# A decoder step on eight cores: dt's chain goes from the GLU pieces to the conformer pieces, closing norms' weights come as rows, constants are filled in on chip, token rows stand in two column halves

## The chip, the cores and the metric

The kernel runs on the 8 cores of one Trainium2 chip. Each core reads the whole stream of weights and works on its own tokens. Times are device microseconds (us) of the slowest core; the time of a kernel is the median of its runs.

## The reference

One layer of a hybrid decoder step, in float32, on a prompt of 256 tokens and on 8 sequences of 8 new tokens, with a model width of 2048:

```python
proj = rmsnorm(x, norm_pre_mix) @ w_in           # columns: z | xBC | dt | glu
xbc = silu(causal_depthwise_conv(xbc, 4 taps))   # xs, B, C
dt = softplus(dt_raw + dt_bias);  A = -exp(a_log)
y = ssd_scan(xs, dt, A, B, C, h0) + d_skip * xs  # 32 heads, 4 groups, state 128
ssd_out = group_rmsnorm(y * silu(z)) * ssd_norm_w
v = glu[:, :2048] * sigmoid(glu[:, 2048:])
conf_out = silu(layernorm(causal_depthwise_conv(v, 31 taps)))
mix = concat(ssd_out, conf_out) @ w_out
x = x + rmsnorm(mix) * norm_post_mix
x = x + rmsnorm(square(relu(rmsnorm(x) @ w_up)) @ w_down) * norm_post_mlp
```

The scan uses `cum = cumsum(dt * A)`, its exponentials, and `exp(cum_i - cum_j)` between pairs of tokens. So everything in it waits for dt. The outputs are the tokens and the new states.

## The kernel before

**The stream.** All large weights stand in one stream of 232 pieces of 128 x 2048 floats (1024 KB). SyncE issues them in order (L362 to L404), each into a slot of a ring. A list of slots with the range of pieces that each may serve (`RAW_SLOTS`, L91) gives every piece its slot and the piece that used it before. SyncE waits until TensorE has used that earlier piece (`used`, a count of finished pieces). The pieces are: 0 to 31 GLU; 32 to 39 four B tiles and four C quarters in turn; 40 to 87 the turns `XZZXZ` five times, `XZ`, `XCC` four times, `X`, and eight `C` (X: a tile of xs, Z: a quarter of a block of z, C: a quarter of a conformer block of `w_out`); 88 to 103 the SSD rows of `w_out`; 104 to 167 `w_up`; 168 to 231 `w_down`. The last X piece (`LAST_X`) is 79.

Seven slots serve pieces 21 to 40; more open as tiles of earlier stages end. The slot `BEFORE_SSD` lies on the tile `x_res`, the core's own 40 token rows, and serves no piece after 96: then the rows are read a second time into it (L483). Piece 88 takes the slot of piece 77, 89 that of 78, and 90 that of 79; 91 to 93 take slots that open when piece 79 has been used. From piece 100 on a piece takes the slot of the piece 13 or more before it.

**Three kinds of pieces on TensorE.** GLU, B and X pieces are split: ScalarE copies the piece to a rounded high part (`high`, L534), VectorE subtracts (`low`, L773), TensorE multiplies high by high, high by low, and low by high (L1204 to L1206, L1281 to L1283). High parts have five buffers for GLU pieces and two from piece 32 on, so a piece's `high` also waits for an earlier piece's use. Z, C and `w_up` pieces go straight into TensorE (`block_piece`, L1324), and so do the SSD rows and `w_down` (`row_piece`, L1337).

**dt's chain.** The order of the small work is written out by hand: each engine's program is a loop over pieces, with steps at given piece numbers. dt is projected after piece 14. Then, on TensorE: three small products that turn dt's columns into token rows (`dt_transposes`, L1237 to L1239) after piece 17; seven products that cumulate (`cumulate`, L1247) after 26; three products that make the pairwise sums (`segments`, L1264) after 29. On VectorE, the softplus series and its ends at pieces 20 to 25 (`dt_start` to `dt_windows`, L847 to L889) and `dt_weights` at 30. On ScalarE, exponentials at 18, 22, 29 (`edec`, L670) and 32 (`lmat`, L681). First user of the results: the scan, behind the last X piece.

**The conformer's convolution.** VectorE convolves 16 channel tiles (`conv`, L834 to L837), one at each piece number of `CONV_AT`.

**The closing norms.** After the SSD rows, and again after `w_down`, the 40 own rows stand in PSUM as four column blocks of 512. ScalarE squares each block (L723), VectorE multiplies each by the norm's weight (L1109), sums, and after a square root makes four scaled sums with the residual (L1130, L1163). The norm's weights are loaded for 40 rows each, as 40 equal rows (`post_mix`, L479, `post_mlp`, L492). SyncE stores the four blocks of the output (L407).

**The constants.** A table of 128 x 1184 floats is loaded in two parts: the identity first, the rest behind six pieces (L366).

Of the kernel before, what the change touches and what calls it, by code (L numbers as in the profile page):

```python
# [30 lines left out]
P = 128  # L31
# [29 lines left out]


# [22 lines left out]
ALWAYS, GLU, BEFORE_SSD = (0, Q_END), (0, Q_BC), (0, Q_SSD + 9)  # L85
# [5 lines left out]
RAW_SLOTS = 5 * [ALWAYS] + [BEFORE_SSD, AFTER_DT] + 2 * [AFTER_HI] + [AFTER_CONV, AFTER_LN] + 3 * [AFTER_X] + 2 * [FROM_SSD]  # L91
# [23 lines left out]
CONV_AT = (28, 32, 34, 36, 38, 40, 42, 44, 46, 47, 49, 51, 52, 54, 55, 56)  # L115
# [18 lines left out]
def build(nc, w_stream, w_dt, x_all, consts, cpar, xpar, hpar, npost, st_conf, st_conf_rows, st_xbc, st_ssm,  # L134
          y_out, v_out, scc_out, raw_out, hp_out, hs_out):
    with ExitStack() as ctx:
# [7 lines left out]
        def place(name, shape, dt=F32, at=None):  # L144
# [19 lines left out]
        eps_col = place("eps_col", [P, 1])  # L164

# [36 lines left out]
        tmp = place("tmp", [MINE, D], at=xs_at)  # L202
        post_mlp = place("post_mlp", [MINE, D], at=xs_at + D)
# [12 lines left out]
        squares = place("squares", [MINE, BLK], at=e_at + 1344)  # L216
# [22 lines left out]
        rmat = place("rmat", [MINE, HEADS, MINE], at=l_at + 1280)  # L239
        post_mix = place("post_mix", [MINE, D], at=l_at)  # L240
# [23 lines left out]
        post_mix_in, post_mlp_in, x_back_in = sem("post_mix_in"), sem("post_mlp_in"), sem("x_back_in")  # L264
# [3 lines left out]
        x_root, x_sum, eps_done, cst_rest_in = sem("x_root"), sem("x_sum"), sem("eps_done"), sem("cst_rest_in")  # L268
# [3 lines left out]
        pad_zero, tap_done = sem("pad_zero"), sem("tap_done")  # L272
# [7 lines left out]
        xe_done, xconv_done, xc_done, xc_trans, b_done, xe_zero, xs_trans = (  # L280
            sem("xe_done"), sem("xconv_done"), sem("xc_done"), sem("xc_trans"), sem("b_done"),
            sem("xe_zero"), sem("xs_trans"))
        cs_done, c_fold, c_raw, c_conv, c_silu, cb_mm, cbm_done, dtw_zero = (
            sem("cs_done"), sem("c_fold"), sem("c_raw"), sem("c_conv"), sem("c_silu"), sem("cb_mm"),
            sem("cbm_done"), sem("dtw_zero"))
# [17 lines left out]
        xn_norm, fold_done = sem("xn_norm"), sem("fold_done")  # L303
        xn_diag, xn_trans, xn_done, xn_zero = (
            sem("xn_diag"), sem("xn_trans"), sem("xn_done"), sem("xn_zero"))
# [9 lines left out]
        upto2 = cst[0:MINE, K_UPTO2:K_UPTO2 + MINE]  # L315

# [21 lines left out]
        CONF_BANK = (6, 7, 5, 0)  # L338

# [6 lines left out]

        def last_in(kind):

            return max(i for i in range(Q_END) if RAW_SLOTS[RAW_SLOT[i]] == kind)

# [6 lines left out]
        def _(sp):  # L357
# [142 lines left out]
        def _(act):  # L500
# [229 lines left out]
            for n in range(4):  # L730
                if n < 2:
                    act.wait_ge(mix_mm, 2)
                else:
                    act.wait_ge(used, Q_UP)
# [960 lines left out]
```

## Time and profile before

| | |
|---|---|
| median of 3 runs | 788.57 us (785.89 to 788.80) |
| the profiled execution, its own time | 789.55 us |
| its span on the slowest core (6) | 787.8 us; the other cores 779.2 to 786.6 us |
| TensorE busy | 638.6 us (81% of the span) |
| VectorE, ScalarE, GpSimd busy | 288.7, 203.2, 42.0 us |
| moved by DMA | 252.56 MB, mean 321 GB/s |

The profile is of one execution. A busy time is the union of an engine's instructions; a share of the span is an average over stages that have different limits. The chain of waits goes back from the last instruction to what released each step. TensorE's matmuls are pipelined, so the durations of neighbours overlap, and what a piece costs is read from the distance of the starts.

### The profile page before, as it was taken

How to read it: one execution, taken by the hardware profiler on the slowest of the kernel's cores; microseconds unless marked ns; L12 is line 12 of the kernel's file. 1: busy time of each engine (PE TensorE's matmuls, PEld its weight loads, DVE VectorE, ACT ScalarE, POOL GpSimd, SP SyncE). 2: the span in 40 equal slices, each digit the busy share in tenths (PEclk: the TensorE clock that was granted, in tenths of full speed). 3: DMA queues.
4: the chain of work that ended last, by engine and by line, in shares of the span. 5: the costliest groups of instructions: out<-in, count | busy, mean ns of one | idle time of the engine just before them, and what ended most of it. 6: DMA issues, size and time to landing. Idle time of an engine off the chain costs nothing.

```text
span 787.8 us, 7907 instructions; the slowest of 8 cores (779.2 to 787.8 us)
## 1 busy us (share of the span) xinstructions
PE 638.6 (81%) x3276; PEld 314.9 (40%) x3276; DVE 288.7 (37%) x382; ACT 203.2 (26%) x322; POOL 42.0 (5%) x74
## 2 busy tenths in 40 slices
PE   2889999999999999999979676777766665665665
PEld 1546665887777877442233222222211111111111
DVE  4779896989895542676030000000000000000002
ACT  4787765544333632121120000000000000000001
POOL 0103000100121000101000000000000000000000
PEclk9999989999999999999879999999999999999999
DMA  8999999799789999999999999999999999999994
GB/s 246 320 344 328 331 331 305 253 327 312 267 275 325 324 319 334 322 318 323 319 342 348 344 335 335 345 339 346 332 344 338 348 340 327 352 338 343 334 326 145
DMA packets 37646, 252.56 MB, mean 321 GB/s; under 512 B 4450, under 2 KB 4578, under 8 KB 7986
## 3 DMA queue, kind: packets, MB, share of 16 engines
q1 hardware_dynamic: 36074, 246.69, 93.8%
q0 software_dynamic: 1536, 5.37, 2.2%
q8 instruction: 26, 0.43, 0.2%
q14 instruction: 10, 0.08, 0.0%
HBM read 249.21 MB, written 3.01 MB: 320 GB/s over the span
## 4 chain that ended last, share of the span: by engine, by line
PE 47%; DMA 45%; DVE 4%; ACT 2%; issue 1%; SPq 1%; DVEq 0%; ACTq 0%
DMA raw<-in_w_stream 44%; PE ps L1324 11%; PE ps L1281 5%; PE ps L1282 5%; PE ps L1283 5%; PE ps L1337 4%; PE ps L1204 3%; PE ps L1206 3%; PE ps L1205 3%; DMA x_res<-in_x_all 1%; PE ps L1372 1%; ACT squares L723 1%; SPq L404 1%; DVE wlo L773 1%; PE ps L1369 1%
## 5 line engine op out<-in xcount | busy, mean ns | idle before, releaser
L1337 PE MATMUL ps<-raw,hid 128*40 128x512 f32 x512 | 127.9, 613 | 68.0 <-DMA raw<-in_w_stream 68.0
L1324 PE MATMUL ps<-raw,xn 128*64 128x512 f32 x512 | 123.4, 611 | 44.4 <-DMA raw<-in_w_stream 43.5
L773 DVE TENSOR_TENSOR wlo<-raw,whi 128x2048 fp32r<-128x2048 f32 x51 | 116.3, 2286 | 42.3 <-ACT whi L534 42.2
L534 ACT ACTIVATE whi<-raw 128x2048 fp32r<-128x2048 f32 x51 | 97.1, 1909 | 27.5 <-DMA raw<-in_w_stream 19.3
L1337 PEld LDWEIGHTS ps<-raw,hid 128*40 128x40 f32 x512 | 28.7, 118 | 166.3 <-DMA raw<-in_w_stream 85.7
L1281 PE MATMUL ps<-xhi,whi 128*128 128x264 f32 x320 | 93.0, 291 | 1.6 <-DVE wlo L773 1.6
L1282 PE MATMUL ps<-xlo,whi 128*128 128x264 f32 x320 | 91.0, 284 | 0.0
L1283 PE MATMUL ps<-xhi,wlo 128*128 128x264 f32 x320 | 90.8, 284 | 0.0
L1324 PEld LDWEIGHTS ps<-raw,xn 128*64 128x64 f32 x512 | 34.0, 138 | 121.3 <-DMA raw<-in_w_stream 52.9
L1158 DVE TENSOR_TENSOR hid<-hrelu 128x160 f32<-128x160 f32 x16 | 5.2, 325 | 187.6 <-ACT hrelu L750 187.6
L1109 DVE TENSOR_TENSOR tmp<-ps,post_mlp 40x512 f32<-40x512 f32 x4 | 2.8, 688 | 184.6 <-ACT squares L723 184.5
L1281 PEld LDWEIGHTS ps<-xhi,whi 128*128 128x128 f32 x320 | 60.5, 189 | 12.9 <-issue 10.8
L1282 PEld LDWEIGHTS ps<-xlo,whi 128*128 128x128 f32 x320 | 60.5, 189 | 0.0
L1283 PEld LDWEIGHTS ps<-xhi,wlo 128*128 128x128 f32 x320 | 60.3, 188 | 0.0
L723 ACT ACTIVATE squares<-ps 40x512 f32<-40x512 f32 x8 | 4.7, 592 | 203.4 <-PE ps L1337 202.9
L1204 PE MATMUL ps<-whi,xhi 128*70 128x512 f32 x128 | 54.2, 423 | 3.0 <-DVE xlo L808 1.6
L1205 PE MATMUL ps<-whi,xlo 128*70 128x512 f32 x128 | 53.0, 414 | 0.0
L1206 PE MATMUL ps<-wlo,xhi 128*70 128x512 f32 x128 | 52.8, 413 | 0.0
L750 ACT ACTIVATE hrelu<-ps 128x160 f32<-128x160 f32 x16 | 4.9, 304 | 142.5 <-PE ps L1555 142.5
L907 DVE SCALAR_TENSOR_TENSOR xacc<-xe,xp,xacc 128x267 f32<-128x267 f32 x60 | 29.8, 496 | 29.7 <-ACT xacc L574 28.2
L1324 PE MATMUL ps<-raw,xu 128*64 128x512 f32 x160 | 40.5, 615 | 0.0
L1324 PE MATMUL ps<-raw,conf 128*64 128x512 f32 x128 | 30.3, 600 | 0.0
(225 smaller groups left out, 573.2 us busy)
## 6 DMA issues: line engine op xcount, KB each, us to landing
raw<-in_w_stream SPq DMA_DIRECT2D x228, 1024.0 KB, 30.6
raw<-in_w_stream SPq DMA_DIRECT2D x16, 256.0 KB, 13.8
xt<-in_x_all SPq DMA_DIRECT2D x1, 1024.0 KB, 16.6
hst<-in_st_ssm POOLq DMA_DIRECT2D x4, 256.0 KB, 11.8
hs_out<-hs_new POOLq DMA_DIRECT2D x4, 256.0 KB, 8.2
hp_out<-hp_new POOLq DMA_DIRECT2D x4, 256.0 KB, 10.5
xt<-in_x_all SPq DMA_DIRECT2D x1, 768.0 KB, 6.9
cst<-in_consts SPq DMA_DIRECT2D x1, 528.0 KB, 24.3
```

Of the source, the lines that this page charges most:

```text
L534: act.activation(whi[HI_SLOT[i]][:], raw[s][:], ACT.Copy).then_inc(hi_done, 1)
L723: act.activation(squares[:], src, ACT.Square, accum_out=stat[0:MINE, col + n:col + n + 1]).then_inc(signal, 1)
L773: dve.tensor_tensor(wlo[s][:], raw[s][:], whi[HI_SLOT[i]][:].bitcast(F32), ALU.subtract).then_inc(low_done, 1)
L907: last = dve.scalar_tensor_tensor(out=out[:, 0:XOUT], in0=e[:, k:k + XOUT], scalar=xp[:, t, k:k + 1], in1=out[:, 0:XOUT], op0=ALU.mult, op ...
L1204: pe.matmul(out, xhi[:, k, GLU_AT:TOK], hi[:, cols], start=k == 0, stop=False)
L1205: pe.matmul(out, xlo[:, k, GLU_AT:TOK], hi[:, cols], start=False, stop=False)
L1206: last = pe.matmul(out, xhi[:, k, GLU_AT:TOK], lo[:, cols], start=False, stop=k == KT - 1)
L1281: pe.matmul(out, hi[:, cols], xhi[:, k, :], start=k == 0, stop=False)
L1282: pe.matmul(out, hi[:, cols], xlo[:, k, :], start=False, stop=False)
L1283: last = pe.matmul(out, lo[:, cols], xhi[:, k, :], start=False, stop=k == KT - 1)
L1324: last = pe.matmul(ps[at:at + TILE, bank, :], stands[:, k, :], w[:, n * BLK:(n + 1) * BLK], start=k < 2, stop=k >= KT - 2)
L1337: last = pe.matmul(ps[at:at + MINE, bank(n), :], stands[:, k, :], w[:, n * BLK:(n + 1) * BLK], start=first, stop=final)
```

## The change

dt's projection stays after piece 14; what follows it goes to pieces 69 to 79, among the conformer pieces. The convolution's steps are spread over that gap. The two rows of closing norm weights are loaded once each (8 KB), spread over the rows by four products with a row of ones on TensorE, and copied from PSUM by ScalarE. Four blocks of the constants are filled in by GpSimd. For the closing norms, column blocks 0 and 2 stand in rows 0 to 39 and blocks 1 and 3 in rows 64 to 103 (`PAIR` is 104), so each operation covers two blocks; the sums of the two halves are added by a product with `pair`. The own rows are read again into a tile of their own, `x_mine`, and the slot on `x_res` serves pieces to the end. The odd blocks of the output are stored from ScalarE's queue.

```diff
-RAW_SLOTS = 5 * [ALWAYS] + [BEFORE_SSD, AFTER_DT] + 2 * [AFTER_HI] + [AFTER_CONV, AFTER_LN] + 3 * [AFTER_X] + 2 * [FROM_SSD]
+RAW_SLOTS = 5 * [ALWAYS] + [AFTER_SCALE, AFTER_DT] + 2 * [AFTER_HI] + [AFTER_CONV, AFTER_LN] + 3 * [AFTER_X] + 2 * [FROM_SSD]
...
-CONV_AT = (28, 32, 34, 36, 38, 40, 42, 44, 46, 47, 49, 51, 52, 54, 55, 56)
+CONV_AT = (20, 25, 29, 32, 34, 36, 38, 40, 42, 44, 46, 48, 50, 52, 54, 56)
...
                 if i == 6:
-                    sp.dma_start(cst[:, K_AFTER:K_LEN], consts[:, K_AFTER:K_LEN]).then_inc(cst_rest_in, 16)
+                    for rows, first, end in ((P, K_AFTER, K_ONES), (MINE, K_UPTO2, K_OWN), (P, K_FOLDDT, K_LEN)):
+                        sp.dma_start(cst[0:rows, first:end], consts[0:rows, first:end]).then_inc(cst_rest_in, 16)
...
-            for n in range(4):
-                sp.wait_ge(out_done, n + 1)
-                sp.dma_start(y_out[:, n * BLK:(n + 1) * BLK], tmp[:, n * BLK:(n + 1) * BLK]).then_inc(y_stored, 16)
+            for b in range(2):
+                sp.wait_ge(out_done, b + 1)
+                sp.dma_start(two_blocks(y_out)[:, 0, b], tmp[0:MINE, b, :]).then_inc(y_stored, 16)
...
+            pool.memset(cst[:, K_ONES:K_ONES + P], 1.0)
+            pool.memset(cst[:, K_MEAN:K_MEAN + P], 1.0 / D).then_inc(pool_made, 1)
...
             pool.dma_start(hp_row[:], hpar).then_inc(hp_in, 16)
+            pool.wait_ge(x_square, 2)
+            for n, row in enumerate((TILE, 96)):
+                pool.dma_start(post_rows[row:row + 1, :], npost[0:1, n, :]).then_inc(post_in, 16)
             pool.dma_start(stc[:], st_conf).then_inc(stc_in, 16)
...
-            pool.dma_start(post_mix[:], npost[:, 0, :]).then_inc(post_mix_in, 16)
             store_states(3)
...
-            pool.dma_start(x_res[:], x_all[PRE:TOK, :]).then_inc(x_back_in, 16)
+            pool.wait_ge(g_trans, 3)
+            pool.memset(x_mine[OWN:TILE], 0.0).then_inc(rows_zero, 1)
+            pool.wait_ge(rows_zero, 1)
+            for a in range(2):
+                pool.dma_start(x_mine[TILE * a:TILE * a + MINE], two_blocks(x_all[PRE:TOK, :])[:, a]).then_inc(x_back_in, 16)
...
-            pool.dma_start(post_mlp[:], npost[:, 1, :]).then_inc(post_mlp_in, 16)
...
-                if i == 22:
+                if i == Q_XZ + 32:
+                    act.wait_ge(hp_in, 16)
+                    act.activation(hp_row[:, 1, :], hp_row[:, 1, :], ACT.Exp).then_inc(nega_done, 1)
                     act.wait_ge(dt_abs, 1)
                     act.activation(dtw[:, 2, :], dtw[:, 1, :], ACT.Exp, scale=-1.0).then_inc(dt_exp, 1)
-                if i == 29:
+                if i == Q_XZ + 38:
                     act.wait_ge(cum_mm, 1)
...
-                if i == 32:
-                    act.wait_ge(seg_mm, 1)
...
+                if i == LAST_X:
+                    act.wait_ge(seg_mm, 1)
...
+            def post_copy(n):
+                act.wait_ge(post_spread, n + 1)
+                act.activation(post[0:PAIR], ps[0:PAIR, 2:4, :], ACT.Copy).then_inc(post_copied, 1)
...
-                square_row(ps[at:at + MINE, n, :], n, 20, out_square)
-            mean_root(20, out_sum, out_root)
+                square_row(ps[0:PAIR, b, :], b, 20, out_square)
+            mean_root(20, 4, out_sum, out_root)
+            for b in range(2):
+                act.wait_ge(out_done, b + 1)
+                act.dma_start(two_blocks(y_out)[:, 1, b], tmp[TILE:PAIR, b, :]).then_inc(odd_stored, 16)
...
-                if i == 20:
+                if i == Q_XZ + 31:
                     dt_start()
-                if i == 23:
+                if i == Q_XZ + 33:
                     dt_series()
-                if i == 24:
+                if i == Q_XZ + 34:
                     dt_end()
-                if i == 25:
+                if i == Q_XZ + 35:
                     dt_windows()
-                if i == 30:
+                if i == Q_XZ + 39:
                     dt_weights()
...
+            dve.wait_ge(xe_done, GROUPS + KT)
+            dve.memset(ps[OWN:TILE, 1, :], 0.0).then_inc(tables_done, 1)
             group_inner(0)
...
-                dve.scalar_tensor_tensor(out=tmp[:, cols], in0=tmp[:, cols], scalar=r, in1=x_res[:, cols],
-                                         op0=ALU.mult, op1=ALU.add).then_inc(out_done, 1)
+            dve.wait_ge(post_copied, 2)
+            r = weighed_root(20, out_square, out_root)
+            for b in range(2):
+                dve.scalar_tensor_tensor(out=tmp[0:PAIR, b, :], in0=tmp[0:PAIR, b, :], scalar=r,
+                                         in1=x_mine[0:PAIR, b, :], op0=ALU.mult, op1=ALU.add).then_inc(out_done, 1)
...
-                if i == 17:
+                if i == Q_XZ + 29:
                     dt_transposes()
-                if i == 26:
+                if i == Q_XZ + 37:
                     cumulate()
-                if i == 29:
+                if i == Q_XZ + 38:
                     segments()
...
+            pe.wait_ge(post_in, 2 * 16)
+            pe.wait_ge(pool_made, 5)
+            spread_post(TILE)
             ssd_pieces(8, 16)
+
+            def sum_pair(bank, col, squared, summed):
+
+                for b in range(2):
+                    pe.wait_ge(squared, b + 1)
+                    last = pe.matmul(ps[0:PAIR, bank, 0:1], pair[0:PAIR, 0:PAIR], stat[0:PAIR, col + b:col + b + 1],
+                                     start=b == 0, stop=b == 1)
+                last.then_inc(summed, 1)
...
+                if i == Q_UP + 8:
+                    pe.wait_ge(x1_root, 1)
+                    pe.wait_ge(post_copied, 1)
+                    spread_post(96)
```

`Q_XZ` is 40, `Q_UP` is 104. With the new list of slots, pieces 100 and later take the slot of the piece one place earlier than before, up to the end.

**How the order moves, on TensorE.** Before, between GLU pieces 26 and 27 (`xhi`, `xlo` are the tokens' parts, `whi`, `wlo` the weights'), the seven products of `cumulate` stand alone:

```order
L1205 MATMUL ps<-whi_173,xlo 70x512
L1206 MATMUL ps<-wlo_157,xhi 70x512
L1247 MATMUL ps<-dtw,cst 128x32 x7
L1204 MATMUL ps<-whi_174,xhi 70x512
L1205 MATMUL ps<-whi_174,xlo 70x512
```

In the changed kernel, from the end of X piece 76 over C pieces 77 and 78 to the start of X piece 79:

```order
L1307 MATMUL ps<-xhi,wlo_167 128x264
L1347 MATMUL ps<-raw_152,conf 64x512 x4
L1271 MATMUL ps<-dtw,cst 128x32 x7
L1347 MATMUL ps<-raw_142,conf 64x512 x4
L1288 MATMUL ps<-rmat,cst 40x480 x2
L1288 MATMUL ps<-rmat,cst 40x320
L1305 MATMUL ps<-xhi,whi_175 128x264
```

`cumulate` (now L1271) and `segments` (now L1288) left the GLU pieces and stand around the last C piece ahead of the last X piece, with only that C piece between them.

**On ScalarE,** before, `edec` waits for `cumulate` between the high copies of GLU pieces 29 and 30:

```order
L534 ACTIVATE whi_176<-raw_143 128x2048
L670 ACT_TABLE_LOAD
L670 ACTIVATE edec<-ps 128x192
L534 ACTIVATE whi_172<-raw_144 128x2048
L534 ACTIVATE whi_173<-raw_145 128x2048
```

In the changed kernel, ahead of and behind the high copy of piece 79 (`whi_175<-raw_143`):

```order
L613 ACTIVATE xs<-xacc_98 128x8
L689 ACT_TABLE_LOAD
L689 ACTIVATE edec<-ps 128x192
L554 ACTIVATE whi_175<-raw_143 128x2048
L591 ACTIVATE xe_95<-ps 128x256
L592 ACTIVATE xe_95<-ps 128x8
L594 ACTIVATE xacc_97<-xe_95,xp 128x267
L707 ACTIVATE lmat<-ps 40x480 x2
L707 ACTIVATE lmat<-ps 40x320
```

`edec`, which waits for TensorE's `cumulate`, now stands directly ahead of the high copy that the last X piece needs; `lmat` stands behind it.

**On VectorE,** before, the series stands between the low parts (`wlo`) of GLU pieces 23 and 24, and its end between 24 and 25:

```order
L773 TENSOR_TENSOR wlo_160<-raw_144,whi_175 128x2048
L858 TENSOR_SCALAR dtw<-dtw 128x96
L859 RECIPROCAL dtw<-dtw 128x96
L860 TENSOR_TENSOR dtw<-dtw 128x96
L861 TENSOR_TENSOR dtw<-dtw 128x96
L862 TENSOR_SCALAR dtw<-dtw 128x96
L864 SCALAR_TENSOR_TENSOR dtw<-dtw 128x96 x4
L773 TENSOR_TENSOR wlo_161<-raw_145,whi_176 128x2048
```

In the changed kernel, at pieces 20 and 21, a convolution stands among the low parts:

```order
L803 TENSOR_TENSOR wlo_160<-raw_144,whi_174 128x2048
L864 TENSOR_TENSOR prod<-vx,cp 128x992
L865 TENSOR_TENSOR prod<-vx,cp 128x248
L867 TENSOR_REDUCE vc<-prod 128x40
L803 TENSOR_TENSOR wlo_164<-raw_148,whi_175 128x2048
```

Three convolutions now stand among the GLU pieces' low parts (at 20, 25 and 29) where one did, and dt's operations are gone from there.

## Rows read from the trace of the kernel before

**Rows 1.** Windows by stage: busy us and count of PE, PEld, DVE, ACT, POOL, clock, DMA share, GB/s.
```profile
54.00:130.00 76.00, 75.32 (x341) 47.45 (x342) 69.08 (x75) 52.77 (x45) 7.37 (x4) 0.92 0.99 331
130.00:250.00 120.00, 118.39 (x812) 90.79 (x811) 99.50 (x116) 52.02 (x97) 16.30 (x26) 0.99 0.88 290
250.00:317.00 67.00, 67.00 (x447) 49.26 (x446) 29.10 (x32) 28.61 (x50) 4.25 (x13) 0.99 0.99 325
317.00:385.00 68.00, 65.49 (x349) 25.03 (x348) 39.37 (x71) 11.37 (x26) 9.26 (x18) 0.99 1.00 317
385.00:770.00 385.00, 267.96 (x1168) 80.03 (x1164) 13.52 (x37) 20.64 (x50) 0.00 (x0) 0.97 1.00 340
```

**Rows 2.** Chain of waits in order of time: start, us, what.
```profile
425.02 5.75 PE ps L1324 x25
430.77 32.92 DMA raw<-in_w_stream
```

**Rows 3.** Tile raw, SyncE, window 311.0:312.0: the one issue, and its landing.
```profile
L400 SPq DMA_DIRECT2D raw<-in_w_stream x1: 328/328/328, 311.0 to 311.0; - x1
DMA to landing us min/median/max: 10.7/10.7/10.7
```

**Rows 4.** Chain of waits, GLU stage: dt's products, and GLU products beside them.
```profile
89.31 0.38 PE ps L1237 x2
...
90.16 0.42 PE ps L1204
...
117.35 0.26 PE ps L1205
...
117.87 1.77 PE ps L1247 x14
...
124.38 0.23 PE ps L1205
...
128.32 2.27 PE ps L1264 x6
```

**Rows 5.** Timelines of ScalarE and VectorE, 119 to 138 us; idle time before, releaser.
```profile
119.68 0.33 ACT L670 ACTIVATE edec<-ps 128x192 f32<-128x192 f32 x1 [2.68 <-PE ps L1247]
133.60 1.92 ACT L534 ACTIVATE whi<-raw 128x2048 fp32r<-128x2048 f32 x1 [8.08 <-PE ps L1206]
125.83 2.29 DVE L773 TENSOR_TENSOR wlo<-raw,whi 128x2048 fp32r<-128x2048 f32 x1
```

**Rows 6.** Windows 85:130, VectorE alone: on tile dtw, then on tile prod.
```profile
85.00:130.00 45.00, 7.35 (x25) 0.90 1.00 332
85.00:130.00 45.00, 2.94 (x3) 0.90 1.00 332
```

**Rows 7.** DMA issues by line: count, KB each, median us to landing.
```profile
cst<-in_consts SPq DMA_DIRECT2D x1, 528.0 KB, 24.3
post_mix<-in_npost POOLq DMA_DIRECT2D x1, 320.0 KB, 9.9
```

**Rows 8.** Timeline of TensorE: the two C pieces behind the last X piece.
```profile
318.26 3.65 PE L1324 MATMUL ps<-raw,conf 128*64 128x512 f32 x16
```

**Rows 9.** Tile raw, SyncE, window 143.0:144.2: the one issue.
```profile
L400 SPq DMA_DIRECT2D raw<-in_w_stream x1: 328/328/328, 144.0 to 144.0; - x1
```

**Rows 10.** Windows of one us behind that issue, columns as in Rows 1.
```profile
145.30:146.30 1.00, 1.00 (x8) 0.54 (x5) 1.00 (x1) 1.00 (x1) 0.00 (x0) 1.00 0.00 0
146.30:147.30 1.00, 1.00 (x10) 1.00 (x10) 0.96 (x3) 0.98 (x2) 0.00 (x0) 1.00 0.83 131
```

**Rows 11.** Timelines of the end: TensorE, ScalarE, VectorE.
```profile
773.71 7.00 PE L1337 MATMUL ps<-raw,hid 128*40 128x512 f32 x20 [0.56 <-DMA raw<-in_w_stream]
781.10 0.59 ACT L723 ACTIVATE squares<-ps 40x512 f32<-40x512 f32 x1
782.87 2.73 DVE L1163 SCALAR_TENSOR_TENSOR tmp<-tmp,stat,x_res 40x512 f32<-40x512 f32 x4
```

**Rows 12.** Timeline of GpSimd: its first wait.
```profile
14.38 0.72 POOL L413 DMA_DIRECT2D wdt<-in_w_dt  x1 [13.93 <-DVE xt L792]
```

More of the change, by code:

```diff
@@ L82 @@
 Q_TAIL = Q_END - 3
-ALWAYS, GLU, BEFORE_SSD = (0, Q_END), (0, Q_BC), (0, Q_SSD + 9)
+ALWAYS, GLU, AFTER_SCALE = (0, Q_END), (0, Q_BC), (2, Q_END)
 LAST_X = X_PIECES[-1]
@@ L164, in build @@
         eps_col = place("eps_col", [P, 1])
+        pair = place("pair", [P, P])
         raw_at = [top[0] + PW * s for s in range(4)]
@@ L201, in build @@
         gjunk = place("gjunk", [MINE, BLK], at=xs_at + 4 * TOK + BLK)
-        tmp = place("tmp", [MINE, D], at=xs_at)
-        post_mlp = place("post_mlp", [MINE, D], at=xs_at + D)
+        tmp = place("tmp", [P, 2, BLK], at=xs_at)
+        post = place("post", [P, 2, BLK], at=xs_at + 2 * BLK)
+        x_mine = place("x_mine", [P, 2, BLK], at=xs_at + 8 * TOK)
         e_at = xs_at + KT * TOK
@@ L215, in build @@
         hrelu = [place(f"hrelu{n}", [P, 4, MINE], at=e_at + 1024 + n * 160) for n in range(2)]
-        squares = place("squares", [MINE, BLK], at=e_at + 1344)
+        squares = place("squares", [P, BLK], at=e_at + 1344)
         diag = place("diag", [MINE, MINE], at=e_at + 1856)
@@ L426, in _ @@
                 last = pool.memset(xe[n][:, 0:XHALO], 0.0)
-            last.then_inc(xe_zero, 1)
+            last.then_inc(pad_zero, 1)
             def load_edge(j):
@@ L722, in square_row, with mean_root @@
                     act.wait_ge(signal, n)
-                act.activation(squares[:], src, ACT.Square, accum_out=stat[0:MINE, col + n:col + n + 1]
+                act.activation(squares[0:PAIR], src, ACT.Square, accum_out=stat[0:PAIR, col + n:col + n + 1]
                                ).then_inc(signal, 1)
-            def mean_root(col, summed, signal):
+            def mean_root(col, bank, summed, signal):
                 act.wait_ge(summed, 1)
-                root(stat[0:MINE, col + 5:col + 6], stat[0:MINE, col + 4:col + 5], 1.0 / D, signal)
-            for n in range(4):
-                if n < 2:
+                root(stat[0:PAIR, col + 5:col + 6], ps[0:PAIR, bank, 0:1], 1.0 / D, signal)
+            for b in range(2):
+                if b == 0:
                     act.wait_ge(mix_mm, 2)
@@ L1080, in _ @@
                     ln_center()
+                if i == Q_XZ + 28:
+                    for a in range(2):
+                        last = dve.tensor_copy(pair[:, TILE * a:TILE * (a + 1)], fold[:])
+                    last.then_inc(tables_done, 1)
                 if i == Q_XZ + 25:
@@ L1246, in total @@
                 def total(n, which, c, start=True, stop=True):
-                    return pe.matmul(ps[:, 7, 96 + n * HEADS:96 + (n + 1) * HEADS], cst[:, which:which + P], dta[c],
+                    rows = MINE if c == 2 else P
+                    return pe.matmul(ps[:, 3, 96 + n * HEADS:96 + (n + 1) * HEADS], cst[0:rows, which:which + P], dta[c][0:rows],
                                      start=start, stop=stop)
@@ L1441, in conf_folds, with spread_post @@
                     pe.matmul(ps[at:at + MINE, n // 2, :], fold[:, 0:MINE], conf_sum[n][:], start=False, stop=False)
+            def spread_post(row):
+                for n in range(4):
+                    at = TILE * (n % 2)
+                    last = pe.matmul(ps[at:at + TILE, 2 + n // 2, :], cst[row:row + 1, K_OWN:K_OWN + TILE],
+                                     post_rows[row:row + 1, n * BLK:(n + 1) * BLK], start=True, stop=True)
+                last.then_inc(post_spread, 1)
             for i in range(LAST_X + 1):
```

194 lines of the change are left out of this document (95 added, 99 removed).

## The prediction

> **What bounds the kernel now.** I read the windows by stage first, the chain of waits second, and then asked of each stage which wait ends last.
>
> From 54 to 317 us TensorE is busy 260.7 of 263 us [rows 1]: the GLU pieces, then the B, C, X and Z pieces. This stretch is as long as TensorE's work in it. The stream of weights is nearly full too up to 130 us (share 0.99, 331 GB/s), but from 130 to 250 us it moves only 290 GB/s, because SyncE has no free slot. At 340 GB/s, the rate of the last long stage, the 50 GB/s that are missing there are 120 x 50 / 340 = 17.6 us of lost transfer time.
>
> From 317 us on the DMA share is 1.00 to the end of the stream [rows 1]. TensorE lives on its backlog until 430.77 us; from there the chain of waits is all DMA [rows 2]. So the end is: the last byte of the stream, and then the closing norm. Work on TensorE counts only as far as it lets bytes move earlier, and a prefetch can't bank more than the ring has slots. The place where the two meet is the end of the last X piece, at 317.0 us. Piece 89 was issued at 311.0 and lands 10.7 us later, at 321.7 us [rows 3]; so at 317.0 there are still 4.7 us of transfers in the queue, and piece 90, whose slot is freed right then, finds the stream running.
>
> **dt's chain on TensorE.** What leaves the GLU pieces: the three transposing products, 90.16 - 89.31 = 0.85 us; the cumulation, 1.77; the segments, 2.27 [rows 4]. That is 4.89 us. Can the GLU pieces use it? The low part of piece 31, the last GLU piece, is done at 125.83 + 2.29 = 128.1 us, while TensorE reaches that piece only when it has finished piece 30, at 133.6 us, which is when ScalarE's wait for TensorE ends [rows 5]. There are 5.5 us of room. VectorE doesn't take them back: dt's operations there were 7.35 us, and the two convolutions that come in beside the one that stays cost 2 x 2.94 = 5.88 us [rows 6]. So the pieces behind the GLU stage end some 4.9 us earlier.
>
> The constants' second load shrinks from 528.0 KB [rows 7] to 64 + 40 + 18.5 = 122.5 KB, by the shapes in the diff. At 331 GB/s that is 1.25 us of stream ahead of the GLU pieces. Ends: 0, if TensorE's own start holds it up, and 1.25; I take 1.0, near the upper end, as the stream is full there. The Trainium skill (DMA: Bandwidth & Descriptors, Specifications) speaks against this edit: runs under 512 bytes don't reach line rate, and one of the three new loads has rows of 37 floats, 148 bytes; by it the 1.0 us would be nearly 0, and the sum 1.0 us smaller. No row shows such a load's price.
>
> What comes back: 0.85 us behind piece 69, 1.77 behind 77, 2.27 behind 78, ahead of the last X piece. A new wait comes with it. ScalarE's `edec` waits for the cumulation and stands ahead of the high copy of piece 79; behind it come that copy and VectorE's low part: 0.33 + 1.92 + 2.29 = 4.54 us [rows 5] and about 0.1 for the handoffs. TensorE covers it with C piece 78, 3.65 / 2 = 1.83 us [rows 8], and the segments, 2.27: 4.10 us. About 0.5 us stays as a wait, which delays the last X piece and all behind it on TensorE. Ends: 0, and 1.5 if table loads fall in between. The low part of piece 76 queues behind dt's series on VectorE, but has the whole of X piece 73 and two C pieces as cover.
>
> So piece 77 is used 4.9 + 1.0 - 0.85 = 5.05 us earlier, 78 3.3 us earlier, and the last X piece only 1.0 - 0.5 = 0.5 us earlier, at 316.5. Pieces 88 and 89 are issued earlier and land some 5.2 us earlier, 89 at 316.5. Then the queue is empty when piece 90's slot comes free. What a restart costs is shown by the one place where the stream ran dry: the issue at 144.0 us [rows 9] brings no byte for 2.3 us, until 146.3, and then they flow [rows 10]. With 2.4 us, 0.1 of it for SyncE's wait, the stream is on at 318.9, at the state that it had at 321.7 before. **Term 1: 2.8 us earlier.** Ends: 0, if the lead of 5 us is lost altogether, and 5.2, if the queue isn't empty yet. I take the middle value that the rows give.
>
> **The closing weights.** Two loads of 320 KB, in the stage from 317 to 385 us with its full stream, become two of 8 KB near the start: 624 KB, 0.639 MB, less. At that stage's 317 GB/s [rows 1, 7]: **term 2: 2.0 us earlier.** The second read of the own rows moves as many bytes as before. Ends: 1.9, at 340 GB/s, and 2.4, were these loads slower than their stage's mean by a fifth. The Trainium skill (DMA: Bandwidth & Descriptors, Why a DMA increments its semaphore by 16 and not by 1) says that a DMA uses as many engines, up to 16, as divide its outer dimension: for 40 rows that is 10. By it the ten would each carry 32 KB instead of 20, an estimate of 1.6 us a load and 3.3 us for both, and the sum would be 1.3 us larger. No row shows the engines of one load.
>
> **The end.** TensorE ends at 780.71 us; the fourth square starts at 781.10, because four squares run one after the other; then the scaled sums take 2.73 us for four blocks [rows 11]. Two operations over 104 rows do the work of four over 40: the sums take 1.37 us, 1.36 less; the second square can start as soon as TensorE ends, 0.35 less. A product of one column on TensorE takes the place of a VectorE sum; the nearest row is half of 0.38 us [rows 4], so about 0.1 more with handoffs. The stores go out on two queues, some 0.1 less. **Term 3: 1.7 us.** Ends 1.0 and 2.0.
>
> **What I cost at nothing.** GpSimd's fills run in its first 13.93 us of waiting [rows 12]. The two spreads of a weight row, four products of 512 columns each, cost TensorE a piece's 1.83 us each [rows 8], and ScalarE copies two banks, about 1.2 us; both lie between 375 and 430 us, where TensorE has a backlog and the end hangs on DMA. Without that cover they would cost 3.7 us. The zeroing of PSUM in the scan (under 0.7 us, a square's length and handoff) runs while TensorE makes the states. GpSimd's first loads now wait for the second token square; their users are pieces behind them. The slot that serves to the end, and from piece 100 an earlier slot for each: with the DMA share at 1.00 there, nothing. The closing norm in the middle gets shorter, under the stream.
>
> **Sum.** 2.8 + 2.0 + 1.7 = 6.5 us. The profiled execution took 789.55 us, 0.98 above the median of 788.57; 788.57 - 6.5 = 782.1 us.
>
> **Rivals.**
> - *The lead is lost.* The last X piece ends when it did, as dt's work comes back ahead of it; the slots of 90 to 93 open at the same time, and the stream starts there as late as before. Terms 2 and 3 alone: 788.57 - 3.7 = 784.9 us. For it: the products only move within a stretch that TensorE bounds. Against: the 4.7 us in the queue at 317 us, which would have been moved by then. Chance 0.22.
> - *The whole lead stays.* The stream, full from 250 us on (0.99), falls so little short that the queue is not empty at 316.5: 788.57 - (5.2 + 2.0 + 1.7) = 779.7 us; with the 10 engines 778.4. Chance 0.20.
> - *The clock makes it slower.* The GLU products follow each other every 0.26 us at 117 us and every 0.23 at 124 [rows 4]: granted clock 0.92 over 54 to 130 us, and 0.99 later [rows 1], with TensorE busy without a break in both. Of the two levels, 1.2 and 2.4 GHz, it is the higher one, cut in part of the stretch. If TensorE, with dt's small products gone, were granted the slower pace through to 317 us, each 10 us of it would cost 1.3 us of TensorE, and once the queue is empty all of that goes to the end. It is slower than before from 6.5 / 0.13 = 50 us more of it; over all of the 190 us from 130 on, 25 us: about 807 us. For it: the denser GLU stage. Against: 0.99 in a stage just as busy. Chance 0.05.
> - *Nothing at all*, each term being taken back by a new wait in the scan or at the piece 79: 788.6 us, chance 0.03.
>
> **How the numbers follow.** The forecast has 0.50. The range of 8 in 10 goes from the rival with the whole lead, with 1 us for the runs' spread, to the lost lead with term 2 and 3 at their low ends (785.7) and a wait of 1.5 us: 778.5 to 787.0 us. A difference of 0.5%, 3.9 us, is about what a measurement of this kernel can tell from no change: faster is below 784.6 us. The forecast, the whole lead, and a third of the lost lead fall there, less a tenth of the forecast for its spread: 0.72. Slower (over 792.5) 0.05, the same 0.23.
>
> **What would show it.** GLU: the low part's stall ahead of piece 32 comes near 133 us instead of 138. From 130 to 250 us the rate rises from 290 to about 304 GB/s (4.9 us of it). The last X piece ends near 316.5 us with a wait of about 0.5 us ahead of it, and the DMA share shows a gap of 2 to 3 us there. From there to the end of the stream all is 4.8 us earlier. The time from TensorE's last product to the end falls from 7.1 to about 5.4 us. Wrong would be: a last X piece later than 318 us, a stream without a gap at 317 us (then the gain is larger), or a gap as long as the lead.

## The result and the profile after

The changed kernel takes 784.63 us (median of 13 runs), the kernel before 788.68 us: a ratio of 0.995, 95% interval 0.9934 to 0.9966. That is 4.05 us less where 6.5 were forecast, inside the range, and on the bound of 0.5% itself. A second comparison gave 781.93 against 787.10 us, 0.9934 (0.9911 to 0.9958). Executions of these kernels come in two states, and the medians here and below count all runs, the ratios only those of the faster state. The profiled execution took 783.89 us, its span is 782.0 us on the slowest core.

The windows by stage of the changed kernel, columns as in [rows 1]:

```profile
54.00:130.00 76.00, 76.00 (x336) 48.13 (x335) 65.44 (x53) 46.88 (x36) 4.03 (x4) 0.90 1.00 338
130.00:250.00 120.00, 118.38 (x821) 90.52 (x819) 97.54 (x114) 51.02 (x99) 15.99 (x28) 1.00 0.90 303
250.00:317.00 67.00, 66.59 (x441) 50.22 (x440) 32.54 (x55) 32.57 (x54) 5.49 (x11) 0.97 0.92 302
317.00:385.00 68.00, 65.43 (x352) 25.14 (x352) 39.80 (x72) 12.39 (x27) 9.95 (x18) 1.00 0.96 306
385.00:770.00 385.00, 270.98 (x1204) 81.33 (x1202) 10.59 (x31) 18.66 (x43) 0.00 (x0) 0.99 1.00 341
```

From 130 to 250 us the rate rose from 290 to 303 GB/s, as forecast (304). But from 250 to 385 us it fell, from 325 to 302 and from 317 to 306 GB/s: what the stream won ahead of 250 us it lost behind it.

ScalarE's timeline at the end of the GLU pieces. The wait for TensorE that ended at 133.60 us [rows 5] ends at 128.01:

```profile
128.01 1.92 ACT L554 ACTIVATE whi<-raw 128x2048 fp32r<-128x2048 f32 x1 [7.92 <-PE ps L1230]
```

The last X piece, by the chain of waits (start, us, what). The cumulation holds `edec`, which holds the high copy, which holds the low part. The first line is the last product of the X piece before:

```profile
301.19 0.12 PE ps L1307
...
303.17 1.80 PE ps L1271 x14
...
305.00 0.02 ACT edec L689
...
305.23 1.91 ACT whi L554
...
307.16 2.30 DVE wlo L803
...
309.50 0.58 PE ps L1305
310.08 0.22 PE ps L1306
```

TensorE's timeline shows what of this is a wait, since C piece 78 and the segments cover most of it:

```profile
309.50 0.58 PE L1305 MATMUL ps<-xhi,whi 128*128 128x264 f32 x1 [0.41 <-DVE wlo L803]
```

0.41 us, forecast 0.5. The products behind it follow each other every 0.22 us, where those of the piece before did so every 0.12: this core's clock is at the lower of its two levels there, 1.2 and not 2.4 GHz (granted 0.50 from 310 to 312 us, in the windows below). ScalarE's copy of the piece's result shows the cost, first on this core, then on core 5, whose clock stayed up:

```profile
317.18 0.38 ACT L591 ACTIVATE xe<-ps 128x256 f32<-128x256 f32 x1 [4.88 <-PE ps L1307]
311.20 0.38 ACT L591 ACTIVATE xe<-ps 128x256 f32<-128x256 f32 x1 [3.32 <-PE ps L1307]
```

ScalarE sits 4.88 us instead of 3.32 in front of the same products: 1.56 us. Now the stream, in windows of this core around 314 us, columns as in [rows 1]:

```profile
310.00:312.00 2.00, 2.00 (x11) 2.00 (x10) 1.12 (x4) 1.97 (x4) 0.00 (x0) 0.50 0.91 336
312.00:314.00 2.00, 2.00 (x15) 2.00 (x14) 0.00 (x0) 0.30 (x2) 0.00 (x0) 0.76 0.58 246
314.00:316.00 2.00, 2.00 (x18) 2.00 (x18) 0.00 (x0) 0.00 (x0) 0.00 (x0) 1.00 0.00 0
316.00:318.00 2.00, 2.00 (x20) 1.97 (x19) 0.00 (x0) 0.79 (x3) 0.55 (x1) 1.00 0.03 8
...
319.00:319.50 0.50, 0.50 (x6) 0.15 (x4) 0.47 (x2) 0.25 (x1) 0.00 (x0) 1.00 0.00 0
319.50:320.00 0.50, 0.50 (x4) 0.14 (x2) 0.50 (x2) 0.02 (x1) 0.00 (x0) 1.00 0.47 147
```

The stream all but stands still from about 313.2 (0.58 of a window of 2 us) to 319.5 us; the last X piece opened the slots at 317.2. The forecast gap was 2 to 3 us. (On this core the X piece is one of those with the lower clock, which makes the gap longer than on most others.) Piece 89, the last ahead of it, was issued at 306.9 and its landing is posted 7.6 us later, at 314.5; in the kernel before it was 321.7 [rows 3].

The end, by the chain of waits:

```profile
767.15 8.90 PE ps L1360 x32
776.06 0.02 issue
776.08 0.70 ACT squares L748 x2
...
776.80 0.69 DVE tmp L1141
...
777.69 0.75 DVE tmp L1187
```

VectorE's timeline has the last sums, two operations now:

```profile
777.69 1.41 DVE L1187 SCALAR_TENSOR_TENSOR tmp<-tmp,stat,x_mine 104x512 f32<-104x512 f32 x2
```

From TensorE's last product to the end are 782.0 - 776.06 = 5.9 us, before 7.1, forecast 5.4. The sums take 1.41 us instead of 2.73 [rows 11], and the last square starts right behind TensorE, both as forecast; behind the last sum, though, the stores take 782.0 - 779.1 = 2.9 us, where they took 787.8 - 785.6 = 2.2.

### The profile page after: what moved, and what is told of

The parts are those of the page before. It is cut to its first block, busy times and chain, and to the rows that moved or that the text cites. A ratio compares the mean times of both kernels' runs of the same rounds, so it can differ in the third digit from the quotient of the medians.

```text
span 782.0 us, 7950 instructions; the slowest of 8 cores (775.8 to 782.0 us)
## 1 busy us (share of the span) xinstructions
PE 639.4 (82%) x3304; PEld 318.2 (41%) x3304; DVE 283.7 (36%) x374; ACT 200.0 (26%) x311; POOL 43.2 (6%) x84
## 4 chain that ended last, share of the span: by engine, by line
PE 48%; DMA 44%; DVE 4%; ACT 2%; issue 1%; SPq 0%; DVEq 0%; ACTq 0%
DMA raw<-in_w_stream 44%; PE ps L1347 10%; PE ps L1305 5%; PE ps L1306 5%; PE ps L1307 5%; PE ps L1360 5%; PE ps L1228 4%; PE ps L1230 4%; PE ps L1229 4%; DVE wlo L803 1%; PE ps L1393 1%; ACT whi L554 1%; PE ps L1390 1%; PE ps L1401 1%; PE ps L1420 0%
## 5 line engine op out<-in xcount | busy, mean ns | idle before, releaser
L1360 PE MATMUL ps<-raw,hid 128*40 128x512 f32 x512 | 123.9, 599 | 69.5 <-DMA raw<-in_w_stream 69.5
L1141 DVE TENSOR_TENSOR tmp<-ps,post 104x512 f32<-104x512 f32 x4 | 2.8, 691 | 200.3 <-ACT squares L748 200.3
L748 ACT ACTIVATE squares<-ps 104x512 f32<-104x512 f32 x4 | 2.4, 597 | 196.7 <-PE ps L1360 196.7
```

The source lines that it names most:

```text
L1360: last = pe.matmul(ps[at:at + MINE, bank(n), :], stands[:, k, :], w[:, n * BLK:(n + 1) * BLK], start=first, stop=final)
```

## The experiments

All runs below were timed in 5 rounds against the kernel before on the same chip. This table holds what the traces of their profiled executions show, each the median over the eight cores: when TensorE was done with the last GLU piece and with the last X piece, when piece 89 landed, when TensorE was done with the last piece of all, and the distance from the last X piece to that. One execution of each kernel was profiled, so a difference of a microsecond between two rows can be the execution's.

```
kernel               GLU end  X end  89 lands    end  distance
before                 134.6  314.1     319.0  776.7  462.4
changed                127.4  313.1     311.6  772.6  459.3
changed, 2nd (a0)      127.4  312.3     310.7  770.0  457.8
e1 edec behind high    128.3  312.7     311.6  770.7  458.3
e2 dt behind X         126.8  307.0     310.8  768.6  461.6
e2b the same           126.9  307.1     310.9  767.8  461.2
e3 bytes back          127.3  312.7     311.2  774.9  461.2
e4 dt in GLU           132.4  311.8     317.1  772.1  459.6
e4b the same           132.0  311.5     315.9  771.0  458.9
e5 one load            128.3  313.8     312.3  772.4  458.3
e6 slot ends early     126.8  312.7     310.9  771.3  458.0
e7 segments first      127.4  307.6     311.8  768.3  461.0
e8 dt's move alone     127.8  313.2     311.9  776.1  462.3
```

**The first four.** My theory was the prediction's: the lead of the pieces ahead of 317 us is worth something at the end. Its rival was the lost lead.

`e1_edec_behind_high`:
```
-                if i == Q_XZ + 38:
+                if i == LAST_X:
                     act.wait_ge(cum_mm, 1)
                     act.activation(edec[:].rearrange("p a h -> p (a h)"), ps[:, 3, 96:96 + 6 * HEADS], ACT.Exp
                                    ).then_inc(cum_exp, 1)
```


> The changed kernel with one move: the exponential of the cumulation (edec) stands behind the high copy of the last X piece (79) on ScalarE, no longer ahead of it. In the changed kernel the last X piece starts after a wait of 0.41 us for its low part on every core, and on three of eight cores (0, 2 and 6) the clock is granted at half right behind it for some 3 us, so that the piece takes about 1.5 us longer there. Theory (the end hangs on when the last X piece opens the slots of pieces 90 to 93, because the stream has run dry by then): the wait goes, the piece ends 0.4 us earlier on all cores, and 1.9 us earlier where the half clock goes with the wait; the empty stretch of the stream shrinks by as much, and the end moves by 0.4 to 1.9 us: about 783.5 us. If the half clock has another reason than the wait, 0.4 us alone. Rival (the lead is lost, the slots don't matter): 784.6 us, as the changed kernel.

Measured: 781.10 against 786.65 us, 0.9933 (0.9918 to 0.9949). The changed kernel has 0.995 and 0.9934 in its two comparisons, so by the ratios the gain is between nothing and 1.3 us, and theory and rival are not told apart. The trace shows the mechanism: the high copy of the last X piece is at 294 us, `edec` comes behind it, and nothing holds the X piece.

```profile
294.08 1.90 ACT L554 ACTIVATE whi<-raw 128x2048 fp32r<-128x2048 f32 x1
303.10 0.33 ACT L689 ACTIVATE edec<-ps 128x192 f32<-128x192 f32 x1 [1.26 <-PE ps L1271]
```

The time from the end of C piece 78 to the end of the X piece is 8.27 us on all eight cores, where the changed kernel has 8.75 to 8.77 on five and 10.29 to 10.31 on three: the wait is gone, and in this execution no core has the lower clock in the X piece.

`e2_dt_behind_last_x` (with ScalarE's and VectorE's parts moved alike):
```
-                if i == Q_XZ + 37:
-                    cumulate()
-                if i == Q_XZ + 38:
-                    segments()
...
+            cumulate()
+            conf_piece(LAST_X + 1)
+            segments()
+            conf_piece(LAST_X + 2)
             group_transposes(0)
-            conf_piece(LAST_X + 1)
-            conf_piece(LAST_X + 2)
```


> The changed kernel with the cumulation and the segments moved from ahead of the last X piece to behind it: cumulation, C piece 80, segments, C piece 81, and then the scan's first transposes; ScalarE's edec and lmat and VectorE's weights go behind the copies and the convolution of that piece. Theory: the last X piece ends earlier by the cumulation's 1.86, the segments' 2.34 and the wait's 0.41 us, together 4.6 us, and up to 1.5 us more where the clock fell; that is most of the 4 to 6 us for which the stream is empty in the changed kernel, so nearly all of it comes back: the empty stretch is 0 to 2 us and the end 4 to 5 us earlier, about 780.2 us. The scan starts some 4 us later on TensorE than it could, but TensorE has a backlog until 430 us. Rival (the lead is lost whatever is done at 317 us, as the stream catches up or the slots behind set the pace): 784.6 us. Second rival (the scan's later start takes the slots of the pieces behind away): 786 to 788 us.

Measured: 778.07 against 786.65 us, 0.9893 (0.9879 to 0.9907), by the ratios 3.2 to 4.5 us below the changed kernel. The theory's case. The stop of the stream is gone, in windows with columns as before:

```profile
308.00:312.00 4.00, 4.00 (x28) 2.54 (x27) 1.81 (x5) 2.68 (x5) 1.17 (x3) 1.00 0.95 324
312.00:316.00 4.00, 4.00 (x16) 1.06 (x14) 0.00 (x0) 1.65 (x4) 0.69 (x2) 1.00 0.98 302
```

The last X piece ends 5 to 6 us earlier than in the changed kernel's two traces, and the end 1 to 4 us earlier: the distance grew by 2 to 4 us. TensorE's timeline says where, in the wait of the scan for VectorE, which started later:

```profile
321.37 1.05 PE L1387 MATMUL ps<-xdt,wmat 40*40 40x64 f32 x16 [3.73 <-DVE wmat L986]
```

`e3_bytes_back`:
```
+            pool.wait_ge(wmat_done, GROUPS)
+            pool.wait_ge(g_done, 3)
+            pool.wait_ge(post_in, 2 * 16)
+            pool.dma_start(again[:], npost[:, 0, :]).then_inc(post_in, 16)
             store_states(3)
...
+            pool.wait_ge(g_trans, GROUPS)
+            pool.wait_ge(post_in, 3 * 16)
+            pool.dma_start(again[:], npost[:, 1, :]).then_inc(post_in, 16)
```


> The changed kernel with two loads of 320 KB added that nobody reads, on GpSimd's queue at the places at which the kernel before loaded the closing norms' weights. They change nothing in the result. Theory of the prediction (term 2: the bytes are paid where the stream is full): 0.655 MB at 317 GB/s, 2.0 us later, 786.6 us. If these loads go over ten engines alone, up to 3.3 us: 787.9 us. Rival (the stretch from 320 to 385 us has transfer time to spare, its DMA share being 0.96 now, or the slots and not the bytes set the pace there): 784.6 to 785.2 us.

Measured: 784.88 against 786.65 us, 0.996 (0.9945 to 0.9976). Against the changed kernel's 0.9934 and 0.995 the bytes cost 0.8 to 2.0 us; by the distance in the table, 461.2 less 457.8 to 459.3, 1.9 to 3.4 us. The forecast of 2.0 lies where both meet, and the rival's 0 to 0.6 us is below both, though the intervals of the ratios overlap, so that the rival is unlikely and not excluded. By the rule of the Trainium skill (DMA: Bandwidth & Descriptors, Why a DMA increments its semaphore by 16 and not by 1) these loads would run on ten engines, 3.3 us by the estimate in the prediction; the same passage has an exception for some copies issued from GpSimd, as these are, which spread over more. The 3.3 us are more than the ratios show and not excluded by the distances.

`e4_dt_in_glu` (ScalarE's and VectorE's parts, the banks, the waits and the convolution's places as in the kernel before):
```
-                if i == Q_XZ + 29:
+                if i == 17:
                     dt_transposes()
-                if i == Q_XZ + 37:
+                if i == 26:
                     cumulate()
-                if i == Q_XZ + 38:
+                if i == 29:
                     segments()
```


> The changed kernel with dt's chain put back into the GLU pieces, in the banks and with the waits of the kernel before; the closing weights as rows, the constants' fills, the halves and the slots stay as changed. Theory (a part of the lead reaches the end): the GLU pieces lose 4.9 us of their 7.2 us of lead, the last X piece ends about where it does now, the stream has less queued at that point and the end is 1.8 to 2.8 us later: 786.4 to 787.4 us. Rival (the lead of dt's move is lost at the last X piece): 784.6 us, no difference. If the tighter slots gain from it: earlier than 784 us.

Measured: 782.29 against 786.65 us, 0.9936 (0.992 to 0.9951): not later than the changed kernel. The theory falls here. The GLU pieces lose their 5.0 us as forecast (127.4 to 132.4), the stream doesn't stop, and the time is the same. Its interval ends at 0.9951, where the theory's 786.4 us would be 0.997. The windows from 308 us, as above:

```profile
308.00:312.00 4.00, 4.00 (x36) 3.97 (x35) 0.00 (x0) 0.83 (x3) 0.59 (x2) 1.00 0.97 326
312.00:316.00 4.00, 4.00 (x20) 1.20 (x18) 3.65 (x7) 1.72 (x5) 1.27 (x3) 1.00 0.96 326
```

**The new theory**: the end follows the end of the last X piece at a nearly fixed distance; a lead that doesn't reach that piece is spent in the stop. The next four ran on one chip, with the changed kernel among them.

> The changed kernel itself, beside the others on the same chip, so that differences of a few tenths of a per cent between them can be read. Its ratio to the kernel before should be 0.995 again, as in the first comparison; on a chip that runs the kernel before in 786.65 us that is 782.7 us.

Measured: 781.93 us, 0.9934 (0.9911 to 0.9958), against 787.10 us before.

> The same kernel as the one with dt's chain back in the GLU pieces, on the same chip as the changed kernel. It had a ratio of 0.9936 to the kernel before, where the changed kernel had 0.995. New theory (the end follows the end of the last X piece, which dt's move leaves where it was; the lead of 5 us of the pieces ahead of it is spent in the empty stretch of the stream): within 0.2% of the changed kernel, or faster by up to 0.2% as it has neither the wait of 0.4 us nor the half clock behind it. Theory of the prediction (the lead is worth 1.8 us and more): slower than the changed kernel by 0.25 to 0.35%.

Measured: 781.39 us, 0.992 (0.9896 to 0.9945), below the changed kernel beside it by 0.5 us (medians) or 1.1 us (ratios), both less than the intervals. The new theory's case.

`e5_constants_one_load` (two small ones of GpSimd's fills stay):
```
-                    for rows, first, end in ((P, K_AFTER, K_ONES), (MINE, K_UPTO2, K_OWN), (P, K_FOLDDT, K_LEN)):
-                        sp.dma_start(cst[0:rows, first:end], consts[0:rows, first:end]).then_inc(cst_rest_in, 16)
+                    sp.dma_start(cst[:, K_AFTER:K_LEN], consts[:, K_AFTER:K_LEN]).then_inc(cst_rest_in, 16)
```


> The changed kernel with the constants' rest loaded as before in one load of 528 KB, and without GpSimd's fills (two small ones stay, for the row of ones that the closing weights need). Theory of the prediction: the 405 KB cost the GLU pieces 1.0 us, and as this moves the last X piece itself, the end is 1.0 us later than in the changed kernel (with the price of all bytes at 331 GB/s, 1.25 us). Rival (the three short loads with their short rows take as long as the long one): no difference. Second rival (TensorE's start holds the GLU pieces up, not the bytes): no difference either, but then piece 10 is used at the same time though it lands later.

Measured: 783.27 us, 0.9946 (0.9926 to 0.9966), above the changed kernel beside it by 1.3 us (medians) or 0.9 us (ratios); the intervals overlap. In the trace the last GLU piece is done 0.8 us later than in that kernel's and the last X piece 1.5 us (313.8 against 312.3), where three cores have the lower clock in it and not one. That fits the forecast of 1.0 us, and no difference is not excluded. By the Trainium skill's rule that rows under 512 bytes don't reach line rate (DMA: Bandwidth & Descriptors, Specifications) the prediction put these 1.0 us at nearly 0; the measured values speak against that and don't settle it, and only the load of 18.5 KB has such rows.

`e6_slot_ends_early`:
```
-ALWAYS, GLU, AFTER_SCALE = (0, Q_END), (0, Q_BC), (2, Q_END)
+ALWAYS, GLU, AFTER_SCALE = (0, Q_END), (0, Q_BC), (2, Q_SSD + 9)
```


> The changed kernel with its sixth slot of the ring closed at piece 97 again, as in the kernel before, so that from piece 100 on each piece waits for a slot that comes free one piece later. The prediction costs the longer slot at nothing, as the DMA share is near 1.00 there: no difference (within 0.2% of the changed kernel). Rival (the stretch from 317 to 385 us is set by the slots now, as its DMA share fell to 0.96): later by 1 to 2 us.

Measured: 782.04 us, 0.9932 (0.9907 to 0.9958), within 0.2 us of the changed kernel by medians and ratios, and its distance is the same (458.0 against 457.8). No gain of the longer slot is seen, as costed; the interval is 2 us to each side.

**The last three**, on one chip.

`e8_dt_move_alone`: the kernel before with the reverse of e4's edit.

> The kernel before with dt's move alone (its chain, banks, waits and the convolutions' places as in the change; constants, closing weights, halves and slots as before). Undoing this part of the change made the changed kernel not slower but about 0.5 us faster in two comparisons. New theory (the end follows the end of the last X piece at a fixed distance of some 459 us, 461 to 462 with the closing weights' bytes; the move takes 5 us from the GLU pieces and puts 5 us and the wait back ahead of that piece): within 1 us of the kernel before, ratio 0.999 to 1.002, with the last X piece ending at the same time to 1 us, and with a stretch of 3 to 6 us ahead of it in which the stream stands still. Theory of the prediction (the lead is worth 1.8 to 2.8 us): ratio 0.9965 to 0.998.

Measured: 787.39 against 787.78 us, 1.0001 (0.9987 to 1.0014). The move alone does nothing, to 0.14%; the prediction's term is outside the interval. Windows from 308 us: the stop is there without the rest of the change.

```profile
308.00:312.00 4.00, 4.00 (x22) 4.00 (x22) 1.09 (x4) 2.25 (x5) 0.00 (x0) 0.57 0.76 305
312.00:316.00 4.00, 4.00 (x36) 3.97 (x35) 0.00 (x0) 0.84 (x3) 0.61 (x2) 1.00 0.02 6
316.00:320.00 4.00, 3.98 (x20) 1.18 (x18) 3.61 (x7) 1.71 (x5) 1.28 (x3) 1.00 0.74 225
```

> The kernel with cumulation and segments behind the last X piece again, on the same chip as the next one. Its ratio to the kernel before was 0.9893; the same again to 0.2%.

Measured: 779.03 against 787.78 us, 0.9897 (0.9881 to 0.9913), as before.

`e7_segments_first` (against e2's kernel; the cumulation also goes to another bank):
```
             cumulate()
-            conf_piece(LAST_X + 1)
             segments()
-            conf_piece(LAST_X + 2)
+            conf_piece(LAST_X + 1)
             group_transposes(0)
+            conf_piece(LAST_X + 2)
+            conf_piece(LAST_X + 3)
...
             group_own(0)
-            conf_piece(LAST_X + 3)
             group_offsets(0)
```


> The same, but the cumulation goes to another bank, so that the segments need not wait for its exponential, and the order behind the last X piece is: cumulation, segments, C piece 80, the scan's first transposes, C pieces 81 and 82. In the kernel with the cumulation and segments behind the last X piece the scan's chain on VectorE starts 4 us later than in the changed kernel, TensorE waits 3.7 us for it, and the distance from the end of the last X piece to the end of the stream is 461.6 us and no longer 458 to 459.5. Theory (that distance grew because the scan's later pieces free their slots later): the scan starts 1.9 us earlier (one C piece less ahead of it), two C pieces fill TensorE's wait, and the end comes 1 to 2 us earlier than there: ratio 0.987 to 0.988. Rival (the distance has another reason, or the DMA share is 1.00 there anyway): no difference, 0.989.

Measured: 777.15 against 787.78 us, 0.9869 (0.9852 to 0.9886), below its neighbour by 1.9 us (medians). The time is the theory's, but against e2b the distance shrank by 0.2 us only (461.2 to 461.0), and the intervals overlap; where the 1.9 us come from is not shown. This is the fastest version, 1.3% below the kernel before; the change as made is 0.5 to 0.7% below.

## Why the prediction came out as it did

*Term 3, the end, 1.7 us forecast: 1.2.* The sums (1.32 us less, forecast 1.36) and the square were right. The stores, forecast 0.1 us less, take 0.7 us more behind the last sum. Half of the output now waits for each sum, so that two stores start at the very end; whether that is the reason wasn't tried.

*Term 2, the closing weights, 2.0 us: e3 fits the mechanism and the size* (0.8 to 2.0 us by the ratios, 1.9 to 3.4 by the distances).

*Term 1, dt's chain and the constants, 2.8 us: the step that failed.* Most of its parts held. The GLU pieces gave 5.0 and 4.6 us in the two pairs of e4 and the changed kernel (forecast 4.9). The constants gave about 1 us by e5, within the noise; as they move the last X piece itself, that reaches the end. The last X piece's wait was 0.41 us (forecast 0.5). That piece ended 0.9 us earlier than before on the median (forecast 0.5), but the two traces differ in more than the change: from 54 to 130 us six cores of the kernel before had a granted clock of 0.92 to 0.96, and six of the changed kernel 1.00. Against e4's two traces the move makes the last X piece end 0.9 to 1.3 us later. What failed is the next sentence, that pieces 88 and 89 carry a lead past that point: "With 2.4 us, 0.1 of it for SyncE's wait, the stream is on at 318.9, at the state that it had at 321.7 before". That was to be worth 2.3 us beyond the X piece's own 0.5; e8 measures the move as nothing, and its distance is that of the kernel before, 462.3 and 462.4 us.

Where the lead goes can be counted with e8 and the kernel before, in means over the eight cores, with times set from the end of the last X piece. These are the landings of some pieces, in us behind that end:

```
piece                    89     90     91     92     93     95     97     99
before                  4.8    9.1   14.2   17.3   21.0   29.7   38.7   47.6
e8 dt's move alone     -1.3    5.8   12.1   16.5   20.2   29.5   39.1   48.0
```

Piece 89 has a lead of 6.1 us. From 8 us ahead of the end of the X piece to the end itself e8 moves 1.81 MB and the kernel before 2.64, 2.6 us less at 325 GB/s; that is the stop, which the prediction had at nothing, as it put the landing of piece 89 at that end and not ahead of it. In the 5 us behind it, 1.15 against 1.66 MB, 1.5 us: the restart, for which the prediction had 2.4 (on core 2 of the changed kernel the slots opened at 317.2 and bytes flow from 319.5).

So at piece 90 3.3 us of the lead are still there, more than the forecast's 2.3. But from 5 to 30 us behind the X piece it is 7.61 against 7.97 MB, 1.1 us: the stream comes back at a lower rate (271 against 299 GB/s at first) though its share is as high. Together 5.2 of 6.1 us; at piece 95 0.2 us are left, and none from piece 97 on. SyncE issues pieces 90 to 102 at the same times behind the X piece in both kernels, to 0.1 us on the median, so the slots don't open later; the two pairs of e4 and the changed kernel show the same loss (6.3 and 6.2 us at piece 89, 0.5 and 0.4 at 92). The prediction counted the restart alone, and took the state of the stream there as kept to the end. Why the rate is lower behind the stop was not tried and stays open. One of the prediction's own signs of being wrong, a gap as long as the lead, is there on core 2: 6.3 us, where the lead was forecast as 5.2.

So the sum of parts that the runs support is about 1.0 for the constants, 2.0 for the weights, 1.2 at the end, and 0 or slightly less than 0 for dt's move: 4.2 us, where 4.05 and, in the second comparison, 5.2 were measured. It is known to a microsecond or two only: e4, which has all of the change but the move, gains 5.0 and 6.3 us by its two ratios. That the time fell into the range is no merit of term 1: the range was drawn to take in the rival "the lead is lost" (784.9 us), and that rival's mechanism is the one that the runs show. Its chance of 0.22 was too small: the prediction's own sentence, that the products only move within a stretch that TensorE bounds, was the stronger argument. The rival with the whole lead needed the queue never to run dry; e2 shows what that takes.

Costed at nothing and so found: the slot (e6). The other items of that list were not run alone. A fall of the clock did come, in another form than the rival's, below.

## What to carry to other kernels

In this kernel, work moved off the bounding engine to a later place ahead of the same release point bought nothing, however much earlier the transfers between ran. So find the instruction that opens the next slots and ask what stands ahead of it. Moving the same work to just behind that point (e2, e7) gave 3 to 6 us, where moving it within the stretch gave none. Price a lead in a stream by what is still queued when the next slot opens, and follow it over the pieces behind the restart before you count it at the end: here 3.3 us at the first piece were 0.2 five pieces later.

## What the runs showed of the hardware

TensorE's clock fell to its lower level behind the cumulation's 14 products of 32 columns and the six products of the segments on some cores, and not on others. In the kernels where a C piece stands between the two and a wait of 0.41 us follows (the changed kernel twice, e3, e5, e6, e8), 14 of 48 cores had it in the last X piece: they took 10.3 us from the end of C piece 78 to the end of the X piece, the others 8.8. In e1, with the same products and no wait, none of eight had it (8.27 us); at 14 in 48 that would come by chance about once in sixteen times. A wait isn't needed, though: in e7 the two stand back to back behind the X piece, and five of eight cores fell between 310.4 and 311.8 us, with no idle stretch over 0.15 us on TensorE from 300 us on. On core 3 the segments stretch, and the C piece behind them takes 3.68 us, where core 4, whose clock stayed up, has 1.94:

```profile
307.27 1.75 PE L1269 MATMUL ps<-dtw,cst 128*128 128x32 f32 x14
308.96 2.87 PE L1286 MATMUL ps<-rmat,cst 40*40 40x480 f32 x6
311.76 3.68 PE L1345 MATMUL ps<-raw,conf 128*64 128x512 f32 x8
...
311.36 1.94 PE L1345 MATMUL ps<-raw,conf 128*64 128x512 f32 x8
```

So whether it is the small products, the wait or both that bring the fall is open. Where it came, the last X piece cost 2.0 us more than in e1 and not the 0.4 of the wait.

A lower clock cost nothing where TensorE doesn't bound. In e1's profiled execution cores 0 to 3 had a granted clock of 0.91 from 385 to 770 us, the others 0.98 to 0.99; over the whole span these are means of 0.95 and 0.99, and the spans are no longer: 773.6 to 778.5 us against 771.3 to 780.9.

```profile
core 0: 775.2 us, clock 0.949
...
core 3: 773.6 us, clock 0.948
core 4: 780.9 us, clock 0.987
```
